# Two feed-forwards behind AdaLN: the offset at the turn in place of two extra columns, and one tile placed 128 bytes further

## The diff under test

Two edits. The tile `hid_lo` lies 128 bytes further, so that its phase is 224 instead of 96; the tiles behind it keep their phases. And `ShiftFeed` and `ShiftRowFeed` are gone: ffn1_2 gets `row_norm` and then `pre_norm`, ffn2_2 gets `pre_norm`. Their hidden matmuls have 256 columns, silu reads PSUM directly, the first two units are interleaved (`_first_two` instead of `_first_hidden`), the gate row comes after both, in banks 6 and 7, and GpSimd's transfers of the mixer's weights come after the second norm. `HybridOut` no longer turns for the next stage and splits the sixth weight chunk itself. The core of it:

```diff
@@ class Core
         self.hid_hi = placed("hid_hi", at, F32R, RING, 2 * TOKENS)
-        at += 4 * RING * 2 * TOKENS
+        at += 4 * RING * 2 * TOKENS + PERIOD // 2
         self.hid_lo = placed("hid_lo", at, F32R, RING, 2 * TOKENS)
@@ class FeedForward
     def _out(self, j, h):
-        return k.bank[4 + 2 * j + h][:, 0:WIDE_FEATURE] if self.shifted else k.bank[4 + j][:, h * TOKENS:(h + 1) * TOKENS]
+        return k.bank[4 + j][:, h * TOKENS:(h + 1) * TOKENS]
...
-        if self.gate and not self.shifted:
+        if self.gate:
             self.gate.tensor(pe)
         self._down(pe, 0, 0, True)
...
-    def _multiply_shifted(self, dve, m, j):
-        dve.tensor_copy(shifts, pair[:, :, TOKENS])
-        dve.tensor_tensor(whole, pair[:, 0, 0:TOKENS], self.rrow, ALU.mult).then_inc(k.gate_scaled.sem, 1)
-        dve.tensor_tensor(up, pair[:, 1, 0:TOKENS], self.rrow, ALU.mult).then_inc(k.up_scaled.sem, 1)
-        dve.scalar_tensor_tensor(whole, up, shifts[:, 1:2], whole, ALU.add, ALU.mult).then_inc(k.raw_ready.sem, 1)
@@ class HybridOut
             if i == 3 and t == 1:
-                self.follow.turn(pe, 0)
                 pe.wait_ge(self.mean, self.mean0 + 1)
...
     def scalar(self, act):
-        for i in range(2, 5):
+        for i in range(2, 6):
             in_hi(self.k, act, self.u0 + i)
-        for c in range(self.early_hi):
-            self.follow.hi(act, c)
@@ the plan
-    feed = ShiftRowFeed(k, plan[-1], mod, 0, "final_norm", row)
-    weights = MlstmWeights(k, feed)
+    plan.extend(row_norm(k, plan[-1], "final_norm", row))
+    weights = MlstmWeights(k, plan[-1])
-    gate = [GateRow(k, mod, 0, (2, 3)), GateRow(k, mod, 1, (0, 1)), GateRow(k, mod, 2, (2, 3))]
-    plan.extend([feed, weights])
-    plan.append(FeedForward(k, feed, "ffn1_in_2", "ffn1_down_2", True, "row", [], gate=gate[0]))
+    gate = [GateRow(k, mod, 0, (6, 7)), GateRow(k, mod, 1, (0, 1)), GateRow(k, mod, 2, (6, 7))]
+    plan.extend(pre_norm(k, plan[-1], mod.scale(0), mod.shift(0)))
+    plan.insert(-1, weights)
+    plan.append(FeedForward(k, plan[-1], "ffn1_in_2", "ffn1_down_2", True, "row", [], gate=gate[0]))
...
-    plan.append(ShiftFeed(k, plan[-1], mod, 2))
+    plan.extend(pre_norm(k, plan[-1], mod.scale(2), mod.shift(2)))
```

More of the change, by code:

```diff
@@ L115 @@
 STAT_AT = {"squares": 0, "mean": 8, "rstd": 16, "half_rstd": 24, "eps_scaled": 26, "acc_squares": 32, "acc_part": 36, "acc_mean": 40,
-           "factor": 44, "shifts": 48}
+           "factor": 44}
 REGIONS = [(t, n) for n in range(D // BLK) for t in range(TT)]
@@ L645, in hi @@
         act.wait_ge(k.turned.sem, self.t0 + c + 1)
-        if c == 0 and self.shift is not None:
-            act.copy(self.feat_hi[:, :, TOKENS:], self.shift)
-        act.activation(self.feat_hi[:, c, 0:TOKENS], self.home(c), ACT.Copy, scale=self.gain_of(c)).then_inc(k.turn_hi.sem, 1)
+        act.activation(self.feat_hi[:, c, :], self.home(c), ACT.Copy, scale=k.col(self.gain, c)).then_inc(k.turn_hi.sem, 1)
     def lo(self, dve, c):
@@ L720, in __init__ @@
         self.z0 = core.acc_times_row.plan(2)
-        self.by_pool = core.sig(f"row_by_pool_{row}").sem
+        self.by_pool = core.sig("row_by_pool").sem
     def wait_value(self, eng, half):
@@ L784, in gpsimd @@
         pool.tensor_tensor(k.stat("factor"), k.stat("acc_mean"), half, ALU.pow).then_inc(k.factor_ready.sem, 1)
[L787 to L833, removed]
 class FeatTurn(Stage):
@@ L1219, in _opens @@
     def _opens(self, h, c):
-        return c == 0 and (h == 0 or self.shifted or not self.silu)
+        return c == 0 and (h == 0 or not self.silu)
     def _hidden(self, pe, m, j):
@@ L1234, in _hidden @@
                     self._spread_rstd(pe)
-                    if self.shifted:
-                        self.gate.tensor(pe)
         pe.wait_ge(k.in_lo_ready.sem, m + g + 1)
@@ L1257, in _first_hidden @@
                     last = self._low(pe, 0, h, c)
-                if q == 0 and h == int(self.shifted) and not isinstance(self.feeds.feeds, Load):
+                if q == 0 and h == 0 and not isinstance(self.feeds.feeds, Load):
                     self.feeds.turn(pe, 1)
@@ L1283, in _spread_rstd @@
         for t in range(TT):
-            last = pe.matmul(k.bank[self.spread_bank][:, t * P:(t + 1) * P], k.c("ones", 0, P), self.diagonal[:, t, :], start=True, stop=True)
+            last = pe.matmul(k.bank[6][:, t * P:(t + 1) * P], k.c("ones", 0, P), self.diagonal[:, t, :], start=True, stop=True)
         last.then_inc(k.rrow_spread.sem, 1)
@@ L1412, in scalar @@
         wait_all(act, self.free)
-        self._units(act, in_hi, self._down_hi, self._activate, self.gate.scalar if self.gate and not self.shifted else None)
+        self._units(act, in_hi, self._down_hi, self._activate, self.gate.scalar if self.gate else None)
         if self.how != "norm":
             in_hi(k, act, self.late)
-    def _shifts(self, j):
-        at = STAT_AT["shifts"] + 2 * j
-        return self.k.small[:, at:at + 2]
     def _multiply(self, dve, m, j):
         k, n = self.k, TOKENS if self.silu else 2 * TOKENS
-        if self.shifted:
-            self._multiply_shifted(dve, m, j)
-            return
         up, whole, hi = k.bank[4 + j][:, 512 - n:512], k.act[:, j, 0:n], k.hid_hi[:, j, 0:n]
@@ L4074, in vector @@
         in_lo(k, dve, self.u0 + 4)
-        for c in range(self.early_lo):
-            self.follow.lo(dve, c)
         self._with_row(dve, 0, 1, False)
         self._with_row(dve, 1, 1, False)
+        in_lo(k, dve, self.u0 + 5)
 def hybrid(core, before, weights, gate):
```

64 lines of the change are left out of this document (12 added, 52 removed).

## What the kernel has to compute

```python
def modulate(h, shift, scale):
    return h * (1 + scale) + shift

h = modulate(rmsnorm_2(x, ffn1_norm[l]), sh1, sc1)
x = x + 0.5 * (1 + g1) * swiglu_2(h, ffn1_w_gate[l], ffn1_w_up[l], ffn1_w_down[l])
h = modulate(rmsnorm_2(x, mix_norm[l]), sh2, sc2)
...                                   # hybrid mixer: block attention and an mLSTM
h = modulate(rmsnorm_2(x, ffn2_norm[l]), sh3, sc3)
x = x + 0.5 * (1 + g3) * swiglu_2(h, ffn2_w_gate[l], ffn2_w_up[l], ffn2_w_down[l])
```

## The kernel as it stood

| | before |
|---|---|
| median of 3 runs | 2865.47 us (2858.51 to 2865.72) |
| profiled execution | 2865.0 us |
| its span, first to last instruction | 2863.2 us |
| mean granted TensorE clock | 0.984 |
| PE busy | 2766.1 us, 97% |
| DVE busy | 1944.9 us, 68% |
| ACT busy | 1195.1 us, 42% |
| POOL busy | 610.4 us, 21% |

### Profiler output for the unedited kernel

One profiled execution on the slowest core, in us unless ns is written; L12 is line 12 of the kernel. 1 busy time (PEld: TensorE's weight loads), 2 busy tenths in 40 slices (PEclk: granted clock), 3 DMA queues, 4 the chain that ended last, 5 costly groups with the idle time before them and its releaser, 6 DMA issues.

```text
span 2863.2 us, 43965 instructions
## 1 busy us (share of the span) xinstructions
PE 2766.1 (97%) x17384; PEld 2446.3 (85%) x17384; DVE 1944.9 (68%) x2181; ACT 1195.1 (42%) x1468; POOL 610.4 (21%) x513
## 2 busy tenths in 40 slices
PE   8999999999999999999999999999999989999998
PEld 7987789989978998998789898888788878888887
DVE  7985665678866986664666656666766657665665
ACT  4343443333353343334443445434443444345433
POOL 5953310048533971000100000000000320000000
PEclk9999999999999999999999999999999999999999
DMA  7654135457535674443344343544554335533542
GB/s 288 259 185 158 53 126 191 184 210 255 209 104 186 255 262 176 178 161 103 118 181 178 140 162 155 205 176 154 185 204 176 120 123 215 196 134 119 210 191 105
DMA packets 126465, 500.31 MB, mean 175 GB/s; under 512 B 11024, under 2 KB 12336, under 8 KB 92960
## 3 DMA queue, kind: packets, MB, share of 16 engines
q1 hardware_dynamic: 112768, 450.39, 43.0%
q0 software_dynamic: 13600, 48.60, 4.9%
HBM read 497.90 MB, written 1.05 MB: 174 GB/s over the span
## 4 chain that ended last, share of the span: by engine, by line
PE 74%; DVE 13%; issue 6%; ACT 3%; DMA 2%; POOL 2%; DVEq 0%; SPq 0%; ACTq 0%; POOLq 0%
PE duo L1207 8%; PE duo L1302 7%; PE duo L1306 6%; PE duo L1310 6%; PE duo L1209 6%; PE duo L1210 6%; PE duo L1217 6%; PE duo L1216 4%; DVE down_lo L360 4%; PE duo L1640 3%; PE duo L1641 3%; PE duo L1645 3%; DVE in_lo L360 2%; DVE hid_hi L1466 2%; DMA ring_in<-in_ffn_in 2%
## 5 line engine op out<-in xcount | busy, mean ns | idle before, releaser
L360 DVE TENSOR_TENSOR in_lo<-ring_in,in_hi 128x2048 fp32r<-128x2048 f32 x295 | 704.9, 2390 | 293.4 <-ACT in_hi L353 293.2
L353 ACT CAST in_hi<-ring_in 128x2048 fp32r<-128x2048 f32 (+1 forms) x293 | 554.8, 1894 | 265.1 <-PE duo L1645 137.9
L360 DVE TENSOR_TENSOR down_lo<-ring_down,down_hi 128x1024 fp32r<-128x1024 f32 (+1 forms) x196 | 370.2, 1889 | 29.5 <-ACT down_hi L353 29.5
L353 ACT CAST down_hi<-ring_down 128x1024 fp32r<-128x1024 f32 (+1 forms) x196 | 260.5, 1329 | 45.4 <-PE duo L1310 44.6
L1302 PE MATMUL duo<-down_hi,hid_hi 128*128 128x512 f32 x984 | 258.5, 394 | 10.5 <-DVE hid_hi L1466 9.3
L1209 PE MATMUL duo<-feat,in_hi 128*128 128x256 f32 (+1 forms) x1056 | 258.6, 285 | 5.2 <-ACT in_hi L353 3.4
L1210 PE MATMUL duo<-feat,in_hi 128*128 128x256 f32 (+1 forms) x1056 | 256.4, 283 | 0.0
L1306 PE MATMUL duo<-down_lo,hid_hi 128*128 128x512 f32 x984 | 254.5, 390 | 0.0
L1310 PE MATMUL duo<-down_hi,hid_lo 128*128 128x512 f32 x984 | 253.3, 389 | 0.0
L1207 PE MATMUL duo<-feat,in_hi 128*128 128x512 f32 x1024 | 250.8, 395 | 0.0
L1207 PEld LDWEIGHTS duo<-feat,in_hi 128*128 128x128 f32 x1024 | 191.3, 188 | 46.5 <-DVE feat L655 6.0
(11 more groups left out here) (522 smaller groups left out, 5508.2 us busy)
## 6 DMA issues: line engine op xcount, KB each, us to landing
ring_in<-in_ffn_in SPq DMA_DIRECT2D x196, 1024.0 KB, 6.1
ring_down<-in_ffn_down SPq DMA_DIRECT2D x132, 512.0 KB, 3.5
ring_down<-in_ffn_down SPq DMA_DIRECT2D x64, 1024.0 KB, 4.8
mod_w<-in_w_ada POOLq DMA_DIRECT2D x72, 512.0 KB, 4.8
ring_in<-in_sb_w_qkv SPq DMA_DIRECT2D x24, 1024.0 KB, 5.1
ring_in<-in_conv_w_in SPq DMA_DIRECT2D x12, 1024.0 KB, 5.1
ring_in<-in_gla_w_in SPq DMA_DIRECT2D x12, 1024.0 KB, 5.1
ring_in<-in_nsa_w_in SPq DMA_DIRECT2D x10, 1024.0 KB, 5.1
```

The source lines that it names most:

```text
L353: act.copy(hi[:, s, 0:n], raw[:, s, 0:n]).then_inc(hi_ready.sem, 1)
L360: dve.tensor_tensor(lo[:, s, 0:n], raw[:, s, 0:n], hi[:, s, 0:n].bitcast(F32), ALU.subtract).then_inc(lo_ready.sem, 1)
```

## On the chip

Run time stayed within half a per cent, up by 0.29%.

| | before | after |
|---|---|---|
| median of 20 runs each | 2865.59 us | 2873.69 us |
| ratio, 95% interval | | 1.0029 [1.0021, 1.0037] |
| span of the profiled execution | 2863.2 us | 2868.5 us |
| mean granted clock | 0.984 | 0.985 |

What follows compares the result with a forecast made beforehand. The prediction took TensorE, busy 97% of the span, as the bound. Columns -4.0, offset 0, boundaries +5.3 and +6.6 summed to +7.9 us on 2865.0, or 2872.9, named as 2873; range 2863 to 2881.

Steps and rivals of the forecast that it cites:

- Part 1, the columns: ffn1_2 and ffn2_2: 256-column matmuls give the ordinary period, 2.0 us off each, together -4.0 us.
- rival 4: both feed-forwards stay at 8.50 us a unit because wide features' place, not columns, cost the excess; 2876.9 us, chance 0.05.
- the tenth: excess per unit of block 2's first feed-forward over an ordinary silu one: 8.50 against 8.40 us.
- Part 2, the offset: hid_lo 128 bytes further, in line 1310's down matmuls: taken as 0.
- rival 3: the offset slows line 1310 to line 1302's price: +5.2 us, 2878 us, chance 0.07.
- the bound: upper limit on the offset's cost if line 1310 fell to line 1302's price: +5.2 us.
- the sign that I had named: in the profile after, line 1310's successor at a mean of 389 ns would show the offset costs nothing.
- Part 3, boundary A: into ffn1_2: two norms and the turn precede the first hidden matmul, +2.75 us, with 2.6 for low clock +5.3.
- Part 4, boundary B: into ffn2_2: cast, squares, norm and turn precede the hidden matmuls, +4.0 us, with 2.6 for low clock +6.6.
- The clock term: one low-clock stretch after PE idles into ffn1_2 and ffn2_2, half its length lost: 2.6 us each.
- rival 1: clock at 0.50 for about 10.24 us into ffn1_2 and ffn2_2, 5.1 lost at either; 2878 us, chance 0.20.
- rival 2: clock does not fall or recovers before dense work; half the loss could pass during eviction waits; 2867.8 us, chance 0.13.

Runs made afterwards that it cites:

- The first experiment: kernel before with only hid_lo placed 128 bytes further; 2870.42 us against 2865.98, ratio 1.0013.
- the filled run: changed kernel without the 128-byte offset, plus unread matmuls ahead of the turn, 40 into ffn1_2 and 24 into ffn2_2; 2866.17 us, 1.0002 of the kernel before.
- The AdaLN edit alone: changed kernel with hid_lo back at its old place, all else of the change kept; 2866.34 us, ratio 1.0002 to the kernel before.
- the order of threes: kernel before, silu units' hidden matmuls taken high by high, high by remainder, remainder by high per weight block; 2865.5 us against 2865.27, ratio 1.0002.
- the run with 192 for the feed-forwards only: kernel before, other silu features and relu weight remainders 192 instead of 64 bytes from what they meet, mixers at 64; 2869.17 us against 2865.27.

## Review

### Why the prediction was right, and where its steps were wrong

- **Part 1, the columns: right in size.** 170.00 to 168.01 without the offset, 4.0 us for both. The time that rival 4 forecast is out; its reason, that the place of the wide features cost a part of the tenth, is neither shown nor excluded.
- **Part 2, the offset: wrong, and this is the step that failed.** I took line 1310's own row for the price of a place that no row had tried, and gave rival 3 a chance of 0.07. Its slowdown is what happened: +5.2 forecast for that case, 6.3 to 6.6 in the rows, 4.4 in the timed comparison. All of the bound was needed, and a little more; the sign that I had named, a mean of 389 ns for the successor of line 1310, reads 396. The sentence of the Trainium skill that I set beside it (SBUF — State Buffer, "Who interferes with whom": "PE and ACT never wait on anyone") speaks of engines that wait for each other and could not carry the 0. The first experiment shows PE slower from the place alone.
- **Part 3, boundary A: the order of the chain right, its norms and the clock too dear.** Forecast 2.75 + 2.6, measured 3.1. The steps, forecast and measured from the same start: last down matmul 2.49 and 2.55; eviction and squares to 4.44 and 4.12; square to the row's norm 3.13 and 2.75; the two multiplications to the last square 2.58 and 2.52; square to the diagonals 3.13 and 2.38; diagonals 0.48 and 0.77; turn 4.3 at full clock and 5.71; first two units 11.35 and 11.48; gate row and two down passes 3.80 and 3.87. The norms' small operations were quicker than at the place I read them from, by about 1.1 us together, and the turn was 1.4 slower. Ahead of the turn PE was idle for 9.59 us, not nearly 11.
- **Part 4, boundary B:** forecast 4.0 + 2.6, measured 3.55. Last hybrid matmul to the last square 3.34 for 3.75, square to the diagonals 2.36 for 3.13, turn 5.15 for 4.3, first two units 11.08 for 11.35.
- **The clock term.** The low stretches came, and at A it was even rival 1's length, 10.24 us. I charged them by length; but PE worked in only 4.47 of the 10.24 us and 3.08 of the 6.83, the rest was idle at any clock. What they cost in the changed kernel's profile is 1.5 at A and 0.9 at B by the filled run, not 2.6 each: less than half of the working part (2.2 and 1.5), since some of the turn waits for evictions in any case. That was the argument that I had written for rival 2 and not followed. By the page TensorE: Matmul & The Clock Gate ("What's actually happening") of the Trainium skill activity releases the throttle; the two stretches at 0.50 behind idle time agree.
- **The sum.** With the measured terms: offset 6.5, A 3.1, B 3.55, columns -4.0, together +9.2, against 8.1 measured (6.0 to 10.6). My terms were 0, 5.3, 6.6 and -4.0, +7.9. An error of -6.5 at the offset met one of +5.25 at the boundaries. The two profiled executions themselves differ by 5.3 only, since other stretches moved the other way: from the first to the second feed-forward (first matmul of the third down pass) it is 387.62 before and 384.81 after, although the offset is in it.
- **What stays open.** The AdaLN edit alone would be +2.65 by the trace of the changed kernel, +4.6 by its own (A 3.28, B 5.32 with the turn at 6.51, in an execution of 2872.53), and was timed at +0.4 (-2.6 to +4.0). Stretches that no edit touches move by as much from one execution to the next: from the third to the fourth feed-forward it is 298.58 before, 301.56 with the AdaLN edit alone and 297.19 with the filling. So its sign is not settled. Why a loaded and a streamed tile slow each other was not shown, only where, and a second cause that slows passes at the same place was met but not isolated.

### What to carry to other kernels

A price that no row shows is not zero because the row that would pay it is the cheapest of its kind: among its own kind such a row has more to lose than to gain. In this kernel a low clock cost less than half of the work inside the low stretch, and far less than half of its length. And a total that comes out is no proof of its terms: only running each edit alone showed that two of them had cancelled.

### What the runs showed of the hardware that I had not expected

- In the third down pass a 512-column fp32r matmul starts 227 ns after the one before when the loaded and the streamed tile lie at the same place modulo 256 bytes, and 232 to 235 ns after it at each difference tried (64, 128, 160). The same place is no guarantee: the first pass of a silu unit takes 232 at it in the kernel before, and ffn1_2's third pass 230 in the run with 192 for the feed-forwards only.
- The 256-column matmuls behave otherwise: 120 ns at differences of 0 and 128, 118 at 64 and 192 in the feed-forwards. In the kernel before, two mixers with the same placement and order stand at 116 and 113 on average (48.80 and 47.70 us for the same 384 matmuls and what lies between them), and with the order of threes a feed-forward's units stand at 118 or at 113; so a second cause is at work that no run here isolates.
